# A hybrid decoder step on one core: the sample's value products laid between the matmuls of w_out

**Profiler page.** How to read it: one execution, slowest core, us unless ns; L and a number is a source line. 1 busy time by engine, 2 the same in 40 slices (tenths; PEclk the granted TensorE clock), 3 DMA queues, 4 the chain that set the end, 5 groups by cost and what they waited for, 6 DMA issues and landing times.

```text
span 1163.5 us, 11226 instructions
## 1 busy us (share of the span) xinstructions
PE 1047.9 (90%) x4079; PEld 548.3 (47%) x4079; DVE 372.2 (32%) x770; ACT 246.6 (21%) x571; POOL 81.1 (7%) x94
## 2 busy tenths in 40 slices
PE   4998899897997999987879989999999999994896
PEld 3443445453445676564454553444444444441442
DVE  4207353544124467354541251111111111101344
ACT  3133122211222232443221111100100100001245
POOL 1000000000003343000000000000000000001100
PEclk9998999997998999967989989999999999998899
DMA  5635033114235463346236066598998998884201
GB/s 190 271 127 153 1 127 127 50 77 157 91 128 167 171 210 95 111 153 193 95 105 237 19 243 217 183 351 313 341 351 315 339 350 320 315 338 174 73 21 55
DMA packets 99275, 213.87 MB, mean 184 GB/s; under 512 B 14977, under 2 KB 46164, under 8 KB 98844
## 3 DMA queue, kind: packets, MB, share of 16 engines
q1 hardware_dynamic: 86016, 184.73, 45.2%
q0 software_dynamic: 4560, 16.84, 3.9%
q10 hardware_dynamic: 8652, 11.68, 2.8%
HBM read 190.92 MB, written 41.14 MB: 199 GB/s over the span
## 4 chain that ended last, share of the span: by engine, by line
PE 68%; DVE 5%; DMA 3%; ACT 3%; SPq 2%; issue 2%; POOL 1%; ACTq 0%; DVEq 0%; POOLq 0%
PE ps L2317 9%; PE ps L2287 9%; PE ps L2293 9%; PE ps L1865 7%; PE ps L1870 6%; PE ps L2379 5%; PE ps L2182 5%; PE ps L2152 2%; PE ps L2252 1%; PE ps L1947 1%; PE ps L1901 1%; PE ps L1873 1%; PE ps L2028 1%; PE ps L1974 1%; DMA EXPERT<-in_cache_win 1%
## 5 line engine op out<-in xcount | busy, mean ns | idle before, releaser
L1865 PE MATMUL ps<-xT,EXPERT 128*128 128x512 f32 x384 | 182.5, 619 | 1.2 <-DVE EXPERT L1216 1.2
L1870 PE MATMUL ps<-EXPERT,xT 128*128 128x384 f32 (+1 forms) x384 | 121.1, 458 | 0.0
L2317 PE MATMUL ps<-EXPERT,dF 128*128 128x512 f32 x256 | 112.6, 592 | 1.6 <-ACT dF L1137 1.6
L2287 PE MATMUL ps<-EXPERT,aF 128*128 128x512 f32 x256 | 112.6, 592 | 1.3 <-DVE aF L1770 1.3
L2293 PE MATMUL ps<-EXPERT,aF 128*128 128x512 f32 x256 | 112.5, 592 | 0.0
L1865 PEld LDWEIGHTS ps<-xT,EXPERT 128*128 128x128 f32 x384 | 71.2, 196 | 80.3 <-issue 77.5
L1870 PEld LDWEIGHTS ps<-EXPERT,xT 128*128 128x128 f32 x384 | 79.1, 240 | 24.9 <-issue 3.0
L2317 PEld LDWEIGHTS ps<-EXPERT,dF 128*128 128x128 f32 x256 | 48.6, 190 | 62.6 <-issue 60.7
L2287 PEld LDWEIGHTS ps<-EXPERT,aF 128*128 128x128 f32 x256 | 48.6, 190 | 62.3 <-issue 60.7
L2293 PEld LDWEIGHTS ps<-EXPERT,aF 128*128 128x128 f32 x256 | 47.4, 190 | 53.6 <-issue 53.6
L2379 PE MATMUL ps<-EXPERT 128*128 128x512 f32 x128 | 58.2, 614 | 5.3 <-DVE EXPERT L1826 5.3
(11 more groups left out here) (417 smaller groups left out, 1167.6 us busy)
## 6 DMA issues: line engine op xcount, KB each, us to landing
EXPERT<-in_moe_w_gate SPq DMA_DIRECT2D x16, 2048.0 KB, 15.2
EXPERT<-in_moe_w_up SPq DMA_DIRECT2D x16, 2048.0 KB, 20.0
EXPERT<-in_moe_w_down SPq DMA_DIRECT2D x16, 2048.0 KB, 10.0
EXPERT<-in_w_in SPq DMA_DIRECT2D x13, 1536.0 KB, 6.6
out_win_sample<-in_cache_win SPq DMA_DIRECT2D x16, 1022.0 KB
Yd<-wk ACTq DMA_DIRECT2D x16, 512.0 KB, 8.4
aF<-in_cache_k_diff SPq DMA_DIRECT2D x32, 192.0 KB, 2.5
aF<-in_cache_v_diff SPq DMA_DIRECT2D x32, 192.0 KB, 2.5
```

What stands on the lines that cost most here:

```text
L1865: last = t.matmul(ps[:, u % 2, :], W_[:, c, c0:c0 + w], xT[:, c, 0:SEQ], start=(c == 0), stop=(c == DC - 1))
L1870: last = t.matmul(ps[:, u % 2, 0:w], rows_, W_[:, c, c0:c0 + w], start=(c == 0), stop=(c == DC - 1))
L2287: last = t.matmul(ps[:, 2 + 2 * b, :], xgT[b][:, c, :], wg_[b][:, c, :], start=(c == 0), stop=(c == DC - 1))
L2317: last = t.matmul(ps[:, 6 + hf, :], hT[b][:, c, :], wd_[b][:, c, hf * 512:(hf + 1) * 512], start=(c == 0), stop=(c == FC - 1))
```

**Old kernel.**

| what | value |
|---|---|
| median of 3 runs | 1163.63 us (1162.15 to 1168.05) |
| profiled execution, its own time | 1165.26 us |
| its span | 1163.5 us |
| PE busy | 1047.9 us, 90% of the span |
| DVE busy | 372.2 us, 32% |
| ACT busy | 246.6 us, 21% |
| POOL busy | 81.1 us, 7% |
| DMA | 213.87 MB, mean 184 GB/s |
| chain that ended last | PE 68%, DVE 5%, DMA 3%, ACT 3% |

**Computes.**

```python
(qa, ka, va, fa, ga), (qb, kb, vb), dil = _split_projection(_rmsnorm(hp, norm_mix[l]), w_in[l], lower_bounds[l])
oa, sa = _hgrn2_chunked(qa, ka, va, fa, s0)
ob = _diff_prompt(qb, kb, vb, lam)
for g, ((win, rate), (qc, kc, vc)) in enumerate(zip(DILATED_PAIRS, dil)):
    o, lse = _dilated_prompt(qc, kc, vc, rate, win // rate)
mix = jnp.concatenate([_hgrn2_readout(oa, ga, hgrn_norm[l]), _diff_readout(ob, diff_norm[l], lam_init),
                       _combine_dilated(outs, lses)], axis=-1)
hp = _post_mixer(hp, mix, p_prompt[l], *post_args)
# sample: the same, with keys and values of 512 past tokens for each of 8 rows
kp = k_pages[page_table].reshape(nb_s, -1, H_B, 2, DK_B)
vp = v_pages[page_table].reshape(nb_s, -1, H_B, DV_B)
ob = _diff_core(q, k_all, v_all, past + jnp.arange(t), jnp.arange(past + t), lam)
def _post_mixer(h, mix, ...):
    h = h + mix.astype(h.dtype) @ w_out_l
    h = h + _hier_moe(_rmsnorm(h, norm_ffn_l), rgw, rgb, rew, reb, wg, wu, wd)
    gate = jax.nn.sigmoid(_rmsnorm(h, norm_ple_l) @ pgw)
    return h + gate * (p_l @ ppw)
```

**Patch.** It keeps all arithmetic. Of the 16 value products of the sample, four stay between the dilated units. Of the others, one lies behind the second mt step and one behind the fourth, and one behind every third matmul of w_out for the first two tiles; dec_out follows. All nine krows units now lie between the dilated units, each with a stage buffer of its own. The sample is the fourth tile of w_out's order. The transposes mt use one pair of PSUM banks instead of two. w_out's weights are loaded in three lots (2, 4, 2 chunks of 128 rows) instead of two (5, 3), into other places; the loads of x (`again`), earlier behind all steps, follow each mt. ACT and DVE do the norms and the residuals of the first two tiles as steps of the list.

```diff
-KR_EARLY = 4
+V_EVERY, V_INSIDE = 3, 4
...
-    side = [("dec_soft",), ("krows", 0), ("dec_norm",)] + [("krows", u) for u in range(1, KR_EARLY)] + [("dec_wt",)]
+    side = [("dec_soft",), ("krows", 0), ("krows", 1), ("dec_norm",)] + [("krows", u) for u in range(2, n_kr)] + [("dec_wt",)]
     side += [("dec_v", u) for u in range(2 * NS)] + [("dec_out",)]
...
+    def place(st):
+        steps.append(st)
+        if st[0] == "dec_v" and st[1] % 2 and st[1] // 2 + 2 < NS:
+            steps.append(("cached", st[1] // 2 + 2, 1))
...
-        if side and not todo and k >= free:
-            steps.append(side.pop(0))
...
-            free = k + C_PACE.get(kind[0], 1)
-    for kind in side:
-        steps.append(kind)
...
+        if side and not todo and k >= free and side[0] != ("dec_v", V_INSIDE):
+            place(side.pop(0))
+            free = k + C_PACE.get(steps[-1][0], 1)
+        if k == 3 * nc_ // 2 + 4:
+            steps.append(("wout_mid",))
     steps += [("ro", i) for i in range(n_ro, NT)]
-    late = [("krows", u) for u in range(KR_EARLY, n_kr)]
+    steps.append(("wout_late",))
     for i in range(NT):
-        steps += [("mt", i)] + late[:1]
-        late = late[1:]
-    return steps + late + [("ro", NT)]
+        steps += [("mt", i), ("again", i)]
+        if i % 2 and side[0][0] == "dec_v":
+            place(side.pop(0))
+    at = 0
+    for p in range(2):
+        for hf in range(2):
+            for cc in range(DC):
+                steps.append(("wo", p, hf, cc))
+                at += 1
+                if side and at % V_EVERY == 0:
+                    place(side.pop(0))
+            steps.append(("res", p, hf))
+        steps += [("rms2", p), ("rows", p)]
+    while side:
+        place(side.pop(0))
+    return steps + [("ro", NT)]
...
-        kst = [[wk[:, k, 2 * SEQ:3 * SEQ] for k in range(2)], [EXPERT[:, z1 + k * SLAB:z1 + (k + 1) * SLAB] for k in range(2)]]
+        xrest = xT[:].rearrange("p c t -> p (c t)")[:, NT * (256 + 2 * HC):]
+        kst = [wk[:, k, 2 * SEQ:3 * SEQ] for k in range(2)] + [xrest[:, k * SEQ:(k + 1) * SEQ] for k in range(3)]
+        kst += [xrest[:, 3 * SEQ + k * SLAB:3 * SEQ + (k + 1) * SLAB] for k in range(4)]
...
-        WO_NOW = 5
-        wout_ = [EXPERT[:, x * D:(x + 1) * D] for x in (0, 1, 2, 3, 4, 8, 9, 10)]
+        WO_NOW, WO_MID = 2, 6
+        wout_ = [EXPERT[:, x * D:(x + 1) * D] for x in (3, 4, 8, 9, 10, 11, 6, 7)]
...
-        SEQ_T = (0, 1, NT, 2, 3)
+        SEQ_T = (0, 1, 2, NT, 3)
...
-        MT_BANK = [2, 4, 2, 4, 0]
+        MT_BANK = [6, 6, 6, 6, 6]
...
+            def wout_mid():
+                wo = a["w_out"][0].rearrange("(c p) n -> p c n", p=P)
+                sp.wait_ge(S_["c_s_pe"], NCU // 2)
+                sp.wait_ge(S_["kr_pe"], NT)
+                for c in range(WO_NOW, WO_MID):
+                    sp.dma_start(wout_[c], wo[:, c]).then_inc(S_["woload"], 16)
+
+            def wout_late():
+                wo = a["w_out"][0].rearrange("(c p) n -> p c n", p=P)
+                sp.wait_ge(S_["c_s_pe"], NCU)
+                sp.wait_ge(S_["kr_pe"], NT + 1)
+                for c in range(WO_MID, DC):
+                    sp.dma_start(wout_[c], wo[:, c]).then_inc(S_["woload_last"], 16)
...
                 if i == 0:
                     pe.wait_ge(S_["c_exp"], NCU)
+                    pe.wait_ge(S_["c_t_ok"], NCU)
+                    pe.wait_ge(S_["c_o_ok"], NT)
                     pe.wait_ge(S_["res_st"], 16 * NT)
...
-                elif i >= 2:
-                    pe.wait_ge(S_["mt_ok"], i - 1)
+                else:
+                    pe.wait_ge(S_["mt_ok"], i)
```

More of the change, by code:

```diff
@@ L269, in key_row_units @@
         out.append((i, (1, 2)))
-    return out + [(i, None) for i in range(NT)] + [(NT - 1, (0,))]
+    return out + [(NT - 1, (0,))] + [(i, None) for i in range(NT)]
 def hybrid_kernel(nc, a, o):
@@ L382, in hybrid_kernel @@
         ACz = EXPERT[:, z1:z1 + NG * NS * 32].rearrange("p (g b r) -> p g b r", g=NG, b=NS)
-        kst = [[wk[:, k, 2 * SEQ:3 * SEQ] for k in range(2)], [EXPERT[:, z1 + k * SLAB:z1 + (k + 1) * SLAB] for k in range(2)]]
+        xrest = xT[:].rearrange("p c t -> p (c t)")[:, NT * (256 + 2 * HC):]
+        kst = [wk[:, k, 2 * SEQ:3 * SEQ] for k in range(2)] + [xrest[:, k * SEQ:(k + 1) * SEQ] for k in range(3)]
+        kst += [xrest[:, 3 * SEQ + k * SLAB:3 * SEQ + (k + 1) * SLAB] for k in range(4)]
         prodC = [dF_[0:96, b * 256:(b + 1) * 256] for b in range(6)]
-        prodC += [EXPERT[0:96, 5 * D + k * 256:5 * D + (k + 1) * 256] for k in range(2)]
-        prodD = xT[:].rearrange("p c t -> p (c t)")[:, DC * NTOK - NS * SLAB:].rearrange("p (b n) -> p b n", b=NS)
+        prodC += [EXPERT[0:96, 5 * D + SEQ + k * 256:5 * D + SEQ + (k + 1) * 256] for k in range(2)]
+        prodD = EXPERT[:, 0:NS * SLAB].rearrange("p (b n) -> p b n", b=NS)
         ds = EXPERT[:, 2 * DC * SLAB + 12 * SEQ:2 * DC * SLAB + 12 * SEQ + NT * SLAB]
@@ L444, in hybrid_kernel @@
         Ub = [wflat[:, k * D:(k + 1) * D] for k in range(3)]
-        Urow = [Ub[0], Ub[1], samp_[:, N_IN - D:N_IN], Ub[2], dflat[:, 10 * P:10 * P + D]]
+        Urow = [Ub[0], Ub[1], Ub[2], samp_[:, N_IN - D:N_IN], dflat[:, 10 * P:10 * P + D]]
         RT = [aflat[:, k * D:(k + 1) * D].rearrange("p (c t) -> p c t", c=DC) for k in range(4)]
@@ L528, in hybrid_kernel @@
         CW = 256 + 2 * HC
-        assert NT * CW <= DC * NTOK - NS * SLAB
+        assert NT * CW + 3 * SEQ + 4 * SLAB <= DC * NTOK
         resid = xflat0[:, 0:NT * CW].rearrange("p (r n) -> p r n", r=NT)
@@ L542, in hybrid_kernel @@
         KR_ALL = [16 * sum(KR_DMAS[k::2]) for k in range(2)]
-        KR_FIRST = [16 * sum(KR_DMAS[k:KR_EARLY:2]) for k in range(2)]
-        WO_AT = {(0, 0): 1, (0, 1): 2, (1, 0): 3, (1, 1): 4, (2, 0): 5, (NT, 0): 6, (2, 1): 7, (3, 0): 8, (3, 1): 9}
+        WO_AT = {(0, 0): 1, (0, 1): 2, (1, 0): 3, (1, 1): 4, (2, 0): 5, (2, 1): 6, (3, 0): 7, (NT, 0): 8, (3, 1): 9}
         WO_ALL = 9
@@ L632, in outputs @@
                 wo = a["w_out"][0].rearrange("(c p) n -> p c n", p=P)
-                sp.dma_start(EXPERT[:, 0:WO_NOW * D].rearrange("p (c n) -> p c n", c=WO_NOW), wo[:, 0:WO_NOW]).then_inc(S_["woload"], 16)
+                sp.dma_start(EXPERT[:, 3 * D:(3 + WO_NOW) * D].rearrange("p (c n) -> p c n", c=WO_NOW),
+                             wo[:, 0:WO_NOW]).then_inc(S_["woload"], 16)
                 out(o["k_diff_sample"].rearrange("l b t h m d -> (l b t) (h m d)"), samp[:, 5 * SLAB:6 * SLAB])
@@ L646, in outputs, with again @@
                             out(rows_, cvT[:, g, i])
+            def wout_mid():
[10 more added lines that the diff above has]
+                    sp.dma_start(wout_[c], wo[:, c]).then_inc(S_["woload_last"], 16)
+            def again(i):
+                src = a["x_prompt"][0, i * P:(i + 1) * P, :] if i < NT else a["x_sample"].rearrange("b t d -> (b t) d")
+                sp.wait_ge(S_["mt_pe"], i + 1)
+                sp.dma_start(XM[0:tile_rows(i), i, :], src).then_inc(xload[i], 16)
             does = dict(slab=load_slab, copy=copy, state_in=state_in, state_out=state_out, q_out=q_out, cached=cached,
-                        outputs=outputs)
+                        outputs=outputs, wout_mid=wout_mid, wout_late=wout_late, again=again)
             for step, *arg in STEPS:
@@ L652, in _ @@
                     does[step](*arg)
+            again(NT)
             n_out = outs[0]
[L655 to L663, removed]
             sp.wait_ge(S_["outs"], 16 * n_out)
@@ L1006, in krows @@
                 act.wait_ge(S_["kr_pe"], u + 1)
[L1007 to L1011, removed]
+                stage = kst[u]
                 w = SLAB if groups is None else 256 * len(groups)
@@ L1044, in mt @@
                 act.wait_ge(S_["mt_pe"], i + 1)
+                if i == 0:
+                    act.wait_ge(kr_out[0], KR_ALL[0])
+                    act.wait_ge(kr_out[1], KR_ALL[1])
                 s.activation(xT[:, :, i * P:i * P + r] if i < NT else xS[:, :, 0:NS],
@@ L1047, in mt @@
                              ACT.Copy).then_inc(S_["mt_ok"], 1)
[L1049 to L1056, removed]
             def inv_rms(i, sem_name):
@@ L1064, in inv_rms, with rms2 @@
                 s.activation(rstd[0:r, i:i + 1], ssq[0:r, i:i + 1], ACT.Exp, scale=-0.5).then_inc(S_[sem_name], 1)
+            def rms2(p):
+                act.wait_ge(S_["hres_ok"], p + 1)
+                inv_rms(SEQ_T[p], "n2_e")
+            does = dict(rms2=rms2, proj=proj, samp_t=samp_t, act_fn=act_fn, log_f=log_f, gate_fn=gate_fn, lev_q=lev_q, io_a=io_a, kt=kt, h_out=h_out, d_s=d_s,
+                        d_t=d_t, d_pv=d_pv, c_s=c_s, c_t=c_t, c_pv=c_pv, krows=krows, dec_soft=dec_soft, dst_v=dst_v,
+                        ro=ro, mt=mt)
+            for step, *arg in STEPS:
+                if step in does:
+                    does[step](*arg)
             def sample_parts(bank, count):
@@ L1079, in half_columns @@
```

(116 more changed lines are left out.)

9 lines of the change are left out of this document (removed).

**Outcome.** The edit cost 0.81% of the run time.

The changed kernel took 1176.39 us (median of 5 runs, 1171.33 to 1176.87), the kernel before 1163.69 us beside it (1162.15 to 1169.37). The ratio, taken from the means, is 1.0081 with a 95% interval of 1.0045 to 1.0116: slower by 0.8%, outside the predicted range. The span of the profiled execution is 1175.1 us, against 1163.5 us.

A forecast was written before the change was run, and what follows sets the result against it. TensorE was taken as the bound, busy 98.3 of 120 us. 30 - 12 - 8.7 - 7 - 3.5 lost about 1 us; fuller clock (3 us) and key rows' waits (3 us) made it about 5 us earlier: 1158.5 us, range 1149 to 1169.

The forecast's parts named there:

- how far the dilated part would shrink: Dilated units: 15.2 us of value products, 8.7 us of sum and 8.5 us of waits leave; w_out begins about 30 us earlier.
- perhaps 8 us: Dilated units: idle time expected to remain after the products leave, taken as the units' own latency.
- the key rows' stage waits: Key rows: waits for their stage buffers expected to be gone, a gain of 3 us.
- Coming back between w_out's matmuls: Among w_out's matmuls: ten products, about 12 us at full clock, the sum 8.7 us, and some 7 us of DMA waits.
- the sum over parts: Sum belonging to the value products: 5.3 + 3.5 = 8.7 us, leaving the dilated units and returning between w_out's matmuls.
- 7 us of waiting for cached values: Between w_out's matmuls: new DMA waits over four samples, some 7 us.
- The 3 us for a fuller clock: Moved value products: running at a fuller clock was to gain about 3 us.
- 5.0 us of work beside 6.8 us of loading: Per sample in w_out: six matmuls of 0.44 us and two products of about 1.2 us, against 6.8 us of loading.
- Transposes on one pair of banks: Mixer's transposes: each waits for ACT's copy of the one before, costing 3 to 4 us more.
- Behind w_out, "the work does not change": After w_out: the order of tiles changes but the work does not; no cost was given.
- The prediction's own way to the slow side: Value loads pace w_out, pauses lower its clock, less filled dilated units keep theirs low: 1171 us; chance of slower 0.16.

**Why the prediction was wrong.**

The forecast was 1158.5 us, 5 us faster; the kernel took 1176.39 us, a ratio of 1.0081 (1.0045 to 1.0116) to the kernel before.

**The main cause.** The time was lost in the dilated part, which reaches from the first dilated scores to the first transpose of the mixer's rows. Part of the dilated results, the residues, goes through device memory there: ScalarE stores them, stands until the last store has landed and issues the read-back, and VectorE's merge waits for that. Taking out twelve value products uncovered this round trip, and the new load order made it longer. 2 MB of w_out were issued 0.15 us behind the read-back's last 16 KB, which then landed after 12.0 us where they had taken 5.4 us. VectorE's merge waited 7.7 us for them and TensorE 5.5 us for the merge. A pause of 6.6 us before it had another reason: ScalarE stood for the store, and its copy of the scores came late. With w_out's load held until the read-back had landed, the landing took 4.7 us, the pause of 5.5 us was gone, that of 6.6 us stayed (6.9 us), and the ratio fell from 1.0081 to 1.003 (1.000 to 1.006, still overlapping with the changed kernel's interval). With the read-back also issued by SyncE, so that ScalarE did not stand for the store, the two pauses were 3.2 and 2.8 us and the ratio 1.001 (0.9984 to 1.0035), clear of the changed kernel's interval. The second cost was the single pair of banks for the transposes, which the forecast had priced: with two pairs again on top of the delayed load, the ratio was 0.9966 (0.9939 to 0.9994). The collision and the bank pair undone together are 1.15%, 13 us, which covers the whole loss and turns it into a small gain.

**The step that failed: how far the dilated part would shrink.** The forecast let w_out begin 30 us earlier, less 3.5 us for the transposes, and left "perhaps 8 us" of idle time in the dilated part. w_out's first product came 12.0 us earlier (587.0 in place of 599.0 us). The dilated part became 14.1 us shorter, 89.0 in place of 103.1 us, and its idle time was 26.1 us, where it had been 20.3 us. The forecast took the idle time of the old trace as caused by what it was booked to, the waits for cached values, and struck it out with them. Those 8.5 us did go, but TensorE's waits for ScalarE's copy of the scores rose from 1.4 to 9.3 us and those for VectorE's merge from 5.4 to 10.5 us. A wait hides every other wait that ends inside it. In the old trace TensorE waited for cached values until 549.9 us; ScalarE, which had stood 4.0 us for the last store, finished its copy at 550.0 us, and the read-back landed at 549.8 us. All three ended within 0.2 us, and only the first had a row. With the products gone, ScalarE's copy ended the first pause, and the read-back, now late, the second.

**What also failed in it.** The diff has four of w_out's eight chunks issued at 535.7 us, beside the read-back; the kernel before issued five ahead of the round trip, at 487.4 us, and three behind it, at 560.5 us. The prediction did not price the move at all. It also counted 3 us for the key rows' stage waits as gone. TensorE had waited 2.9 us in the dilated part for ScalarE's copies of key rows, and in the changed kernel it still waited 2.9 us for them, so this gain did not come; the five key-row units that moved there brought over 2 us of work besides. The weights themselves were in time in either place; what cost time was the small transfer that they ran beside.

**Coming back between w_out's matmuls: too dear by 6 us.** Expected were 12 us for ten products, 8.7 us for the sum over parts and 7 us of waiting for cached values, 27.7 us; the part grew by 21.4 us. This is the part from w_out's first product to the last residual sum. The sum over parts took its 8.7 us, ten products took 9.4 us (0.78 and 1.10 us each), and the waits for DMA did not come at all. The remaining 3.3 us are two pauses of 0.7 and 0.9 us behind VectorE and about 2 us more in w_out's own records (59.2 in place of 57.2 us). The 3 us for a fuller clock held: all sixteen products took 17.5 us in place of 20.3 us. The forecast set 5.0 us of work beside 6.8 us of loading for each sample. But it took 0.44 us as one matmul of w_out, and the profile has two records for each matmul that the kernel lists: 128 records for 64 matmuls. A product behind every third matmul means six records between two products, 2.77 us; a sample is two such stretches and two products, 601.93 - 594.51 = 7.4 us of the chain. That is more than the 6.8 us that the forecast took for loading, and no load was late.

**Transposes on one pair of banks.** Priced at 3 to 4 us. The stretch grew by 2.2 us, although the key rows had left it, and two pairs took 3.2 us from it. This term held; the two value products laid in the stretch had no term.

**Behind w_out, "the work does not change".** True of the work. Yet from the lists to the experts the changed kernel took 21.8 us, the one before 18.6 us. The twenty records of small matmuls that make the lists took 4.46 us at half clock (0.50) in place of 2.41 us (0.95), and the eight behind them 6.40 in place of 5.22 us. All kernels with the single bank pair had 20.2 to 21.9 us here, the one with two pairs 18.6 us, but the latter also lost 3.5 us to a lower clock in w_out's part (0.96 in place of 1.00). So a dip of the clock lands in one part or in another; why it lands where it does stays open.

**The rivals.** The prediction's own way to the slow side was that value loads would pace w_out and lower its clock. The clock there was 1.00 and no wait for a load was left. Its other half, that the dilated units keep their low clock, came true (0.73, and 0.76 before). So its figure of 1171 us is near the measured time by luck, in that no load paced w_out. That moving the products was itself a mistake is refuted: with all sixteen back among the dilated units and all else as changed, the ratio is 1.0195 (1.016 to 1.023), 8 to 13 us worse than the change as made. With eight there it is 1.0102 (1.0065 to 1.0139), not to be told from the change as made. That the key rows, now all in the dilated part, held it up is not borne out: without five of the nine units, and with w_out's load held, the ratio moved from 1.003 to 1.0014, within the noise of both. What stays open is why the changed kernel with all products inside is so slow: its dilated part is 11.8 us longer than before, with five more units of key rows in it, and 28.8 us of it are idle, in place of 20.3 us. Its read-back landed in 5.1 us, so the collision is not the reason; the bank pair and its waits account for about 3 us of the whole, and no run isolates the rest.

**The rule on queues.** The Trainium skill, "DMA: Bandwidth & Descriptors", section "Queues, rings and completion order", says that SyncE and ScalarE have rings of their own on the same 16 DMA engines and that an engine serves its rings in turn, packet by packet. The trace agrees that the two queues share the engines: with the load on SyncE's queue beside it, the last 16 KB of a read-back issued earlier on ScalarE's queue, behind 512 KB on the same queue, took 12.0 us in place of 5.4 us, with the DMA engines 7 tenths busy or more for nearly nine of them. No row here shows the turn taking itself.

**What to carry to other kernels.**

A row of waits names only the wait that ended last. Before idle time is struck out with the wait it is booked to, look at what else was in flight in the same microseconds and when it landed: that is the pause that remains. When a large load gets a new place in a queue, ask which small transfer with a waiting engine it will run beside, on any queue, and hold the large one until the small one has landed if it has slack. Filler work that waits for its own data is better laid among matmuls that need nothing: the same products took 0.78 and 1.10 us there, at full clock, and up to 1.5 and 2.1 us, at half clock in places and with 8.5 us of waits for their data, among the short dependent steps of the kernel before.

**What was not expected of the hardware.**

- The last 16 KB of a read-back on one queue took 12.0 us beside 2 MB issued 0.15 us later on another queue, and 4.2 to 5.1 us in the runs where that load came later.
- The granted clock of the same program differs from execution to execution, and the time goes with it. The kernel with w_out behind the read-back ran ten times: 1163.7 us at a mean clock of 0.957, 1168.5 us at 0.951, 1173.2 us at 0.945. In the dilated part, full of short steps, the profile of one kernel had 0.81 and that of a nearly equal one 0.58, which made 14.5 us of busy time. Stage times of single profiles are to be checked against the timed ratio. The Trainium skill, "TensorE: Matmul & The Clock Gate", section "What's actually happening", says that the clock is gated by how busy TensorE has been and has two levels, 1.2 and 2.4 GHz; the half clock of 0.50 in the transposes of the run with all products inside, with a pause of 1.2 us before each, fits that.
- The twenty records of the lists' matmuls took 388 ns each at the lower level (granted clock 0.50) and 269 ns at the higher (0.95 over the stretch).
